# A hybrid decoder step: the low parts of the down weights on GpSimd, in one program order with its gathers

**Trace summary.** How to read it: one execution, slowest core, us unless ns; L and a number is a source line. 1 busy time by engine, 2 the same in 40 slices (tenths; PEclk the granted TensorE clock), 3 DMA queues, 4 the chain that set the end, 5 groups by cost and what they waited for, 6 DMA issues and landing times. The chain is left out here.

```text
span 2686.5 us, 32441 instructions
## 1 busy us (share of the span) xinstructions
PE 2127.7 (79%) x11800; PEld 1880.9 (70%) x11800; DVE 1308.6 (49%) x1381; ACT 844.1 (31%) x1173; POOL 313.5 (12%) x312
## 2 busy tenths in 40 slices
PE   3999998999984767888867238879629999999970
PEld 2999998999984666787653128857527888888850
DVE  7312204444415531105552655443238889889855
ACT  3211112232212321102121600011117777777732
POOL 0000000000006510011112000000031111111103
PEclk9999999999997666557678559978759999999985
DMA  3665222323323229313222534232238999999937
GB/s 93 242 236 194 77 78 87 116 86 112 99 83 106 87 72 234 75 36 101 64 71 61 200 129 155 76 129 94 96 137 350 403 401 408 405 401 408 406 154 277
DMA packets 200040, 472.72 MB, mean 176 GB/s; under 512 B 29897, under 2 KB 151657, under 8 KB 186900
## 3 DMA queue, kind: packets, MB, share of 16 engines
q1 hardware_dynamic: 136052, 315.90, 33.1%
q10 hardware_dynamic: 48000, 79.29, 8.0%
q0 software_dynamic: 15904, 76.42, 7.9%
HBM read 376.64 MB, written 121.93 MB: 186 GB/s over the span
## 5 line engine op out<-in xcount | busy, mean ns | idle before, releaser
L2116 DVE TENSOR_TENSOR k_w_lo<-expert_raw,k_w_hi 128x4096 fp32r<-128x4096 f32 x96 | 424.2, 4421 | 113.5 <-ACT k_w_hi L2068 113.5
L2068 ACT CAST k_w_hi<-expert_raw 128x4096 fp32r<-128x4096 f32 x96 | 348.9, 3636 | 147.6 <-PE k_pu L76 58.7
L74 PE MATMUL a_acc<-w_hi,x_hi 128*128 128x256 f32 x936 | 261.0, 279 | 6.1 <-ACT o_tm L383 4.1
L75 PE MATMUL a_acc<-w_lo,x_hi 128*128 128x256 f32 x936 | 259.8, 278 | 0.0
L76 PE MATMUL a_acc<-w_hi,x_lo 128*128 128x256 f32 x936 | 259.8, 278 | 0.0
L74 PE MATMUL a_acc<-x_hi,w_hi 128*128 128x384 f32 x672 | 228.3, 340 | 7.4 <-DVEq L289 6.3
L75 PE MATMUL a_acc<-x_lo,w_hi 128*128 128x384 f32 x672 | 226.9, 338 | 0.0
L76 PE MATMUL a_acc<-x_hi,w_lo 128*128 128x384 f32 x672 | 226.9, 338 | 0.0
L74 PEld LDWEIGHTS a_acc<-w_hi,x_hi 128*128 128x128 f32 x936 | 176.6, 189 | 8.5 <-ACT o_tm L383 4.6
L76 PEld LDWEIGHTS a_acc<-w_hi,x_lo 128*128 128x128 f32 x936 | 176.0, 188 | 0.0
L75 PEld LDWEIGHTS a_acc<-w_lo,x_hi 128*128 128x128 f32 x936 | 175.7, 188 | 0.0
(11 more groups left out here) (398 smaller groups left out, 4419.1 us busy)
## 6 DMA issues: line engine op xcount, KB each, us to landing
expert_raw<-in_w_expert_gate SPq DMA_DIRECT2D x32, 2048.0 KB, 9.9
expert_raw<-in_w_expert_up SPq DMA_DIRECT2D x32, 2048.0 KB, 11.8
expert_raw<-in_w_expert_down SPq DMA_DIRECT2D x32, 2048.0 KB, 11.5
scratch_o_moe<-k_out ACTq DMA_DIRECT2D x32, 512.0 KB, 11.5
scratch_u_tm<-o_tm ACTq DMA_DIRECT2D x117, 128.0 KB, 1.7
w<-in_w_in SPq DMA_DIRECT2D x28, 512.0 KB, 5.1
w<-in_w_in SPq DMA_DIRECT2D x13, 1024.0 KB, 15.0
scratch_gate_cm<-o_gate ACTq DMA_DIRECT2D x16, 576.0 KB, 2.8
```

Source lines behind the costliest of these rows:

```text
L74: nc.tensor.matmul(out, one_pass(a_hi), one_pass(b_hi), start=(i == 0), stop=False)
L75: nc.tensor.matmul(out, one_pass(a_hi), one_pass(b_lo), start=False, stop=False)
L2068: nc.scalar.copy(one_pass(w_hi[:, kind, :]), raw[:, c % NRAW, :]).then_inc(s_hi, 1)
L2116: nc.vector.tensor_tensor(one_pass(w_lo[:, kind, :]), raw[:, c % NRAW, :], w_hi[:, kind, :], ALU.subtract).then_inc(s_lo, 1)
```

**Old kernel.**

| what | before |
|---|---|
| time, median of 3 (lowest to highest) | 2686.15 us (2683.47 to 2699.86) |
| profiled execution, time / span | 2688.13 / 2686.5 us |
| busy in the span: TensorE, VectorE, ScalarE, GpSimd | 2127.7, 1308.6, 844.1, 313.5 us |
| busy from 2040 to 2580 us (540.00 us, expert stage): TensorE, VectorE, ScalarE, GpSimd | 540.00, 479.43, 395.63, 76.11 us |
| the same stretch: granted clock, DMA share, GB/s | 1.00, 0.99, 400 |
| granted clock from 2012 to 2016 us, as the stage starts, TensorE busy for 4.00 of 4.00 us | 0.50 |
| low parts on VectorE, 128 x 4096, 96 times | 424.2 us, 4421 ns each |

**Task.**

```python
def run_block(args):
    xb, e = args                                   # 128 x 1024 rows of one expert
    hb = jax.nn.silu(xb @ w_eg[e]) * (xb @ w_eu[e])    # gate and up: 1024 x 512 each
    return hb @ w_ed[e]                            # down: 512 x 1024
```

**Modification.** GpSimd makes the low part of each down matrix, with the same subtraction, and VectorE keeps those of gate and up. The counter of finished low parts becomes three, one for each kind, so that TensorE and SyncE wait for the kind they need. In GpSimd's program the low part for expert n - 2 stands ahead of the load of the row numbers and the gather for expert n.

```diff
-        s_hi, s_lo = sm("hi"), sm("lo")
+        s_hi, s_lo = sm("hi"), [sm(f"lo{kind}") for kind in range(3)]
...
                 for c in range(NRAW, 3 * NE):
-                    sp.wait_ge(s_lo, c - NRAW + 1)
+                    kind, n = WEIGHT_ORDER[c - NRAW]
+                    sp.wait_ge(s_lo[kind], n + 1)
                     sp.dma_start(raw[:, c % NRAW, :], expert_weight(T, c)).then_inc(s_raw[c % NRAW], 16)
 
             @block.gpsimd
             def _(pool):
+                def down_lo(n):
+                    c = WEIGHT_PLACE[DOWN, n]
+                    pool.wait_ge(s_hi, c + 1)
+                    nc.gpsimd.tensor_tensor(one_pass(w_lo[:, DOWN, :]), raw[:, c % NRAW, :], w_hi[:, DOWN, :],
+                                            ALU.subtract).then_inc(s_lo[DOWN], 1)
+
                 for n in range(NE):
                     u, i = n % 2, n // 2
                     if n >= 2:
+                        down_lo(n - 2)
                         pool.wait_ge(s_xt, n - 1)
                     pool.dma_start(ids[:, u:u + 1], T["ids"][tall(n), :]).then_inc(s_id[u], 16)
                     pool.wait_ge(s_id[u], (i + 1) * 16)
...
+                down_lo(NE - 2)
+                down_lo(NE - 1)
...
                 def weight_lo(kind, n):
...
-                                            ALU.subtract).then_inc(s_lo, 1)
+                                            ALU.subtract).then_inc(s_lo[kind], 1)
...
-                weight_lo(DOWN, 0)
                 for n in range(NE):
                     hidden_split(n)
...
-                    if n + 1 < NE:
-                        weight_lo(DOWN, n + 1)
...
                 def down(n):
-                    pe.wait_ge(s_lo, WEIGHT_PLACE[DOWN, n] + 1)
+                    pe.wait_ge(s_lo[DOWN], n + 1)
                     pe.wait_ge(s_hlo, n + 1)
```

More of the change, by code:

```diff
@@ L2178, in gate @@
                 def gate(n):
-                    pe.wait_ge(s_lo, WEIGHT_PLACE[GATE, n] + 1)
+                    pe.wait_ge(s_lo[GATE], n + 1)
                     pe.wait_ge(s_xlo, n + 1)
@@ L2186, in up @@
                 def up(n):
-                    pe.wait_ge(s_lo, WEIGHT_PLACE[UP, n] + 1)
+                    pe.wait_ge(s_lo[UP], n + 1)
                     if n > 0:
```

**Outcome.** Run time went up by 28.2%.

The changed kernel took 3448.44 us (median of 4, 3441.19 to 3457.12) against 2687.91 us (2683.47 to 2699.86): a ratio of 1.2822, with a 95% interval of 1.277 to 1.2873. It is 760.5 us slower. The prediction was 3390 us, with a range of 3200 to 3560.

A forecast was written before the change was run, and what follows sets the result against it. TensorE waits for rows gathered behind GpSimd's subtraction: 5.1 + 8.9 + 6.5 + 8 + 12.3 = 40.8 us, about 42 with the lower clock. That is 23.5 us more for 30 experts, about 700 us: 3390 us, range 3200 to 3560.

The forecast's parts named there:

- all this had been issued nearly one expert earlier: Row-number load and gather on GpSimd: before the change, said to be issued nearly one expert earlier than in the new order.
- Unloading VectorE shortens nothing by itself: Expert stage: VectorE's low parts are already hidden behind TensorE, busy 540.00 of 540.00 us, so removing a third gains nothing.
- The period: Time for each expert in the changed kernel: terms of 40.8 us, about 42 us with the lower clock.
- output copy and cast: ScalarE after the end of down n-3: copies the output, then casts, done 5.1 us later.
- subtraction on GpSimd: Low part of down n-2 after ScalarE's cast: 4096 columns, extrapolated to about 8.9 us.
- row numbers: GpSimd's load after the subtraction: 5.8 us under load, perhaps longer; 6.5 us in the sum.
- gather: Fetch of the rows after the row numbers: 13.7 us under load, taken as 8 since the queues then drain.
- transposes, up, down at full clock: TensorE once the rows are there: about 1.3 us of transposes, up and down 5.5 us each, together 12.3 us.
- lower clock: TensorE after some 20 us of idling: granted clock falls to 0.50, perhaps costing 1 to 3 us in each burst.
- row numbers and gather as two latencies, the second one in queues that had drained: GpSimd's transfers after the subtraction, counted one after the other: 6.5 us, then 8 us as the queues drain.
- The hindrance between VectorE and GpSimd: VectorE and GpSimd hindering one another, an alternative to slower transfers: a period of about 47 us.
- The strongest way to the other side: Gather not held so long behind the subtraction, rows in time, TensorE packed: 2685 us; chance of within 1% 0.02.

**Why the prediction was right, and where it was not.**

**The main cause.** In GpSimd's program the low part of down n - 2 stands ahead of the gather for n. That low part cannot be begun before TensorE has finished down n - 3 and ScalarE has copied and cast for 5.2 us, so the gather is issued far too late for TensorE, which waits about 23 us for rows in each expert (594.3 us in 26 waits). With the same subtraction on the same engine, only placed two experts later, the kernel took 2768.53 us instead of 3448.44 us: the order accounts for 680 of the 760.5 us lost. With no subtraction on GpSimd at all, but with the same wait ahead of the gather, it took 3238.03 us. How far the new order moves the gather was even understated. The prediction said that before, all this had been issued nearly one expert earlier. In the kernel before, the row numbers for an expert n went out at 2398.96 us, 29 us ahead of the output copy behind down n - 3 (2428.05); in the changed kernel they went out 14 us behind it (2731.31 to 2745.27). That is 43 us, more than two experts of 18.2 us; the predicted period does not use it.

**"Unloading VectorE shortens nothing by itself": consistent, not isolated.** TensorE was busy for 540.00 of 540.00 us in the stage before; no run did the unloading alone.

**The period, said to be about 42 us for each expert: 43.4 us in the mean.** The terms, as measured in one period of 43.7 us:

| term | predicted, us | trace, us |
|---|---|---|
| output copy and cast | 5.1 | 5.2 |
| subtraction on GpSimd | 8.9 | 8.8 |
| row numbers | 6.5 | 7.3 |
| gather | 8 | 7.3 |
| transposes, up, down at full clock | 12.3 | 12.3 |
| lower clock | 1 to 3 | 2.8 (2.2 in the mean of the stage) |

The scaling of GpSimd's time from 512 columns (1268 ns) to 4096 (8842 ns, median) held. The Trainium skill, "GPSIMD Engine Reference", section "3.1 Elementwise — side-by-side cycle accounting", gives about 2.6 cycles an element for such an operation, which at 1.2 GHz would be 8.9 us by estimate; the trace agrees. At 43.4 - 18.2 = 25.2 us for 30 experts the sum is 756 us, against 760.5 measured. The prediction's 3390 us was short by 58 us, 2 us in each period.

**The step that was wrong in kind: row numbers and gather as two latencies, the second one in queues that had drained.** Their sum was right (14.5 us said, 14.6 found), in part by luck: the row numbers took 0.8 us more and the gather 0.7 us less than said, and the queues had not drained. While the gather ran, the DMA engines were busy for 0.86 of the time, at 366 GB/s. I had seen the gate and up weights coming at that moment, 2 MB each, but counted nothing for them in the gather. With the row numbers loaded ahead of the subtraction, 7.3 us should have left the period; the kernel took 3467.85 us, and nothing was gained, because the gather then landed after 15.0 us instead of 7.3. Of these 15.0 us, 4.0 are a longer issue on GpSimd (5.00 us, not 1.00), which waited for VectorE. The rest is the company of the weights, with which the rows land: holding them back until the rows had landed brought that kernel down by 201 us, to 3266.85 us, and left 3.3 us behind the issue where there had been 10.0. So these 14.6 us are for a good part a transfer of 4.7 MB whose start is tied to the end of the subtraction. That this holds in the changed kernel too is read from its trace and not tested alone.

**The hindrance between VectorE and GpSimd, put only at the slow end of the range: it is there, and where the gather's issue falls decides what it costs.** VectorE's subtraction of the gate weights took 9.01 us instead of 4.42, as it stood still while GpSimd subtracted. In the changed kernel this delays the request for the up weights by some 4.3 us, into the gather's transfer; no run took this stall alone away. The issue of the gather comes when VectorE has finished there, and takes 1.00 us. In other orders it does not. With GpSimd only waiting and VectorE doing all subtractions, the issue began during one of them in 23 of 29 experts and took 4.4 to 5.2 us; these periods lasted 37.3 to 39.4 us. In the other 6 it took 0.98 us, and the period 33.0 to 33.7. So part of the 550 us which that kernel loses is this hindrance and not the order, and its distance of 210 us to the changed kernel is less than a subtraction of 8.8 us costs.

**The strongest way to the other side, that the rows arrive in time: no.** It needs another order, and even then a cost of about 80 us is left. In the run with the low part two experts later GpSimd's own loop took 20.25 us (subtraction 8.9, row numbers and waiting for them 7.6, issue of the gather 3.7), more than TensorE's 18.2 us. The issue falls into a subtraction of VectorE here too; at 1.00 us for it the loop would be 17.6 us by estimate, so most of these 80 us may be the hindrance. No run shows this.

**What stays open.** The costs of the order, of the subtraction (210 us with the order unchanged), of the hindrance and of the collision with the weights (201 us, measured with the row numbers loaded early) overlap and do not add up; how the 760.5 us would be divided among them has no single answer from these runs. Three of these runs were timed once: GpSimd only waiting, the row numbers early, and the weights held back.

**What to carry to other kernels.**

Ahead of an engine's DMA issues put only work whose inputs are ready earlier than the point at which the DMA has to go out; find this point for the work's own releaser (here the end of the product before), not for the work. When a transfer comes late, look at what else is requested at the same moment by the same event: shortening the steps before it gains nothing if it then lands with the others. And count an engine's whole loop, waits for its own DMAs and the time for issuing them included, against the period of the engine that sets the pace.

**What the runs showed of the hardware that I had not expected.**

The exclusion between VectorE and GpSimd works both ways, and takes in the issue of gathers. VectorE's subtraction, with both inputs in SBUF, took 9.01 us from 2740.61 us, when GpSimd's ran until 2745.34: the overlap of 4.7 us, in which it got nowhere, and then 4.3 us, about its usual 4.42. Its cast and its subtraction that read PSUM kept their 0.69 us under GpSimd's subtraction (2737.39 and 2738.15 us).

The other way, the issue of the indirect DMA on GpSimd took 1.00 us with VectorE idle. When it began 0.05 us or more after the start of a subtraction of SBUF operands, it ended 0.84 to 0.88 us after that subtraction's end, in every such case of all seven kernels: at 2407.86 after 2407.01 in the kernel before, at 2588.82 after 2587.96 where GpSimd only waited for the high part, at 2760.03 after 2759.17 with early row numbers, and at 2676.81 after 2675.94 with the weights held back. The issue of the plain DMA that loads the row numbers kept its 0.56 to 0.61 us under the same subtractions. The gather's issue takes the row numbers from SBUF and the plain one has no operand to read there; that this makes the difference is a guess that no run tests.

The Trainium skill, "SBUF — State Buffer", section "Who interferes with whom", says that a VectorE instruction with two SBUF inputs and a GpSimd instruction that reads SBUF contend for a pair of ports under an exclusive lock, so that whichever comes second fully blocks; the traces of the two subtractions agree. The same page says in "SBUF: two separate sides" that GpSimd cannot write its DMA descriptors while VectorE runs in a two-port mode. In "Who interferes with whom" it says that an operation like the subtraction here did not stall a DMA; the held issues here were all behind such a subtraction, so for a gather the measurement says otherwise. Its rule for a copy on VectorE, in "A bandwidth-pool intuition that's wrong", that the DMA is blocked until about 115 ns after the end of VectorE's operation, also differs from the 0.86 us here, where a gather of 128 rows is issued.
